# Alternating the score products of the long rows between two softmax maps in a decoder layer

## The diff under test

For the first 16 units too, both maps' scores are now made by one function, which alternates between the maps product by product; it waits for both score slots before its first product, and both masks come at its end. In iterations 0 to 13 the first four weight blocks of unit u are turned ahead of the scores of unit u+2. The later iterations keep their order.

```diff
-            def scores(u, m):
+            def both_scores(u):
                 n = UNITS[u][0] + 1
-                slot_free(u, m)
+                slot_free(u, 0)
+                if not one_bank(u):
+                    slot_free(u, 1)
                 for c0 in range(0, n, 4):
                     c1 = min(n, c0 + 4)
-                    dst = score_tile(u, m, P * n)[:, P * c0:P * c1].rearrange("p (k n) -> p k n", n=P)
-                    for i, (w, moving) in enumerate(parts(u, m, c0)):
-                        pe.matmul(dst, w, moving, start=(i == 0), stop=(c1 < n and i == 2))
-                mask(u, m)
+                    for i in range(3):
+                        for m in range(2):
+                            dst = score_tile(u, m, P * n)[:, P * c0:P * c1].rearrange("p (k n) -> p k n", n=P)
+                            w, moving = parts(u, m, c0)[i]
+                            pe.matmul(dst, w, moving, start=(i == 0), stop=(c1 < n and i == 2))
                 mask(u, 0)
                 mask(u, 1)
...
-            for u in range(2):
-                for m in range(2):
-                    scores(u, m)
+            both_scores(0)
+            both_scores(1)
             for u in range(H * T):
-                for group in range(2):
-                    if u + 2 < H * T and not one_bank(u + 2):
-                        scores(u + 2, group)
-                    elif u + 2 < H * T and group == 0:
-                        both_scores(u + 2)
...
+                wide = u + 2 < BIG
+                if wide:
+                    turn_weights(u, 0)
+                if u + 2 < H * T:
+                    both_scores(u + 2)
...
+                if not wide:
+                    turn_weights(u, 0)
+                if UNITS[u][0] // 4:
+                    turn_weights(u, 1)
                 if u:
                     values(u - 1)
```

More of the change, by code:

```diff
@@ L1498, in slot_free @@
                     pe.wait_ge(exp_done, last_in_slot(u, m))
-            def scores(u, m):
-                n = UNITS[u][0] + 1
-                slot_free(u, m)
-                for c0 in range(0, n, 4):
-                    c1 = min(n, c0 + 4)
-                    dst = score_tile(u, m, P * n)[:, P * c0:P * c1].rearrange("p (k n) -> p k n", n=P)
-                    for i, (w, moving) in enumerate(parts(u, m, c0)):
-                        pe.matmul(dst, w, moving, start=(i == 0), stop=(c1 < n and i == 2))
-                mask(u, m)
             def both_scores(u):
@@ L1514, in both_scores @@
                 slot_free(u, 0)
-                for i in range(3):
-                    for m in range(2):
-                        w, moving = parts(u, m, 0)[i]
-                        pe.matmul(score_tile(u, m, P * n).rearrange("p (k n) -> p k n", n=P), w, moving,
-                                  start=(i == 0), stop=False)
+                if not one_bank(u):
+                    slot_free(u, 1)
+                for c0 in range(0, n, 4):
+                    c1 = min(n, c0 + 4)
+                    for i in range(3):
[3 more added lines that the diff above has]
+                            pe.matmul(dst, w, moving, start=(i == 0), stop=(c1 < n and i == 2))
                 mask(u, 0)
@@ L1591, in project_out @@
                 project_part(t, b, range(KD), bank(4 + b))
-            for u in range(2):
-                for m in range(2):
-                    scores(u, m)
+            both_scores(0)
+            both_scores(1)
             for u in range(H * T):
-                for group in range(2):
-                    if u + 2 < H * T and not one_bank(u + 2):
-                        scores(u + 2, group)
-                    elif u + 2 < H * T and group == 0:
-                        both_scores(u + 2)
[L1603 to L1608, removed]
+                wide = u + 2 < BIG
[3 more added lines that the diff above has]
+                    both_scores(u + 2)
+                if part_turned(u):
+                    turn_part(*part_turned(u))
+                if u >= FIRST_OUT:
+                    early_out(*out_step(u))
+                if not wide:
+                    turn_weights(u, 0)
+                if UNITS[u][0] // 4:
+                    turn_weights(u, 1)
                 if u:
```

## What the kernel has to compute

```python
def diff_attention(q, k, v, lam):      # q, k: (B, S, 4 heads, 2 maps, 64); S = 1024
    def block(args):                   # 128 queries at a time
        q_blk, i = args
        s = jnp.einsum('bhmqd,bhmkd->bhmqk', q_blk, kt, preferred_element_type=jnp.float32)
        mask = key_pos[None, :] <= q_pos[:, None]
        s = jnp.where(mask, s, NEG_INF)
        p = jax.nn.softmax(s, axis=-1)
        a = p[:, :, 0] - lam * p[:, :, 1]
        return jnp.einsum('bhqk,bhkv->bhqv', a.astype(vt.dtype), vt)
```

## The kernel as it stood

| what | before |
|---|---|
| median of 3 runs | 1223.02 us (1222.55 to 1228.86) |
| the profiled execution | 1222.74 us, span 1220.9 us |
| scores of the long rows on PE | first at 272.8 us, last at 362.5 us of the span |
| one iteration with 8 blocks at the lower clock (from 291.54 us, start to start of map 0's products) | 11.1 us |
| one iteration with 7 blocks (from 308.46 to 314.31 us) | 5.85 us |
| one iteration with 5 blocks (from 350.35 to 355.01 us) | 4.66 us |
| six score products of a 5-block row, one map | 1.17 us |
| start of the first turn of four blocks to start of the next score product (7 blocks) | 0.54 us |
| start of a mask product to start of the maximum that it releases | 0.27 us |

### Its profile

One profiled execution on the slowest core, in us unless ns is written; L12 is line 12 of the kernel. 1 busy time (PEld: TensorE's weight loads), 2 busy tenths in 40 slices (PEclk: granted clock), 3 DMA queues, 4 the chain that ended last, 5 costly groups with the idle time before them and its releaser, 6 DMA issues.

```text
span 1220.9 us, 15188 instructions
## 1 busy us (share of the span) xinstructions
PE 1095.4 (90%) x5344; PEld 897.4 (73%) x5345; DVE 825.3 (68%) x797; ACT 666.8 (55%) x803; POOL 361.1 (30%) x450
## 2 busy tenths in 40 slices
PE   5999999969997899962899999999999999999930
PEld 4888888846885678862688888888888888888820
DVE  5422136665676443359489899888898898988826
ACT  5222122133675443232378778777787877878720
POOL 4038039930275433102021312222122112222110
PEclk9999999995998999985899999999999999999975
DMA  8211110030010010151699999999999999999729
GB/s 282 85 45 51 52 43 9 1 138 17 19 35 19 19 36 35 70 225 38 256 356 381 386 387 381 391 409 385 400 403 373 390 382 386 370 367 364 281 95 395
DMA packets 66572, 267.37 MB, mean 219 GB/s; under 512 B 15073, under 2 KB 15713, under 8 KB 49633
## 3 DMA queue, kind: packets, MB, share of 16 engines
q1 hardware_dynamic: 55584, 245.82, 52.6%
q0 software_dynamic: 9792, 16.80, 3.7%
q10 hardware_dynamic: 1152, 4.19, 0.8%
HBM read 259.96 MB, written 25.69 MB: 234 GB/s over the span
## 4 chain that ended last, share of the span: by engine, by line
PE 82%; DVE 7%; POOL 4%; ACT 2%; DMA 2%; issue 2%; POOLq 0%; SPq 0%; ACTq 0%; DVEq 0%
PE ps L1543 12%; PE ps L1545 12%; PE ps L1544 12%; PE ps L1696 10%; PE ps L1417 7%; PE ps L1701 5%; PE ps L1427 5%; PE ps L1429 5%; PE ps L1428 5%; PE ps L1508 4%; PE ps L1538 2%; POOL rp L575 1%; POOL inv L537 1%; DVE h L1408 1%; PE ps L1632 1%
## 5 line engine op out<-in xcount | busy, mean ns | idle before, releaser
L720 ACT ACTIVATE ew_hi<-ew_raw 128x2048 fp32r<-128x2048 f32 x198 | 374.2, 1914 | 74.6 <-DMA ew_raw<-in_expert_w_up 45.3
L1336 DVE TENSOR_TENSOR ew_lo<-ew_raw,ew_hi 128x2048 fp32r<-128x2048 f32 x132 | 296.2, 2288 | 31.0 <-ACT ew_hi L720 30.3
L1543 PE MATMUL ps<-ew_hi,xT_hi 128*128 128x512 f32 x528 | 210.6, 399 | 7.1 <-DVE ew_lo L1336 4.8
L1545 PE MATMUL ps<-ew_hi,xT_lo 128*128 128x512 f32 x528 | 207.2, 393 | 0.0
L1544 PE MATMUL ps<-ew_lo,xT_hi 128*128 128x512 f32 x528 | 206.8, 392 | 0.0
L1343 DVE TENSOR_TENSOR ew_lo<-ew_raw,ew_hi 128x2048 fp32r<-128x2048 f32 x66 | 150.0, 2291 | 23.6 <-ACT ew_hi L720 23.5
L659 POOL COPY idx<-slots 128x1 int32 (+1 forms) x33 | 42.0, 1273 | 291.7 <-ACT y L720 291.7
L1427 PE MATMUL ps<-w_hi,hn_lo 128*128 128x512 f32 x320 | 125.6, 393 | 0.8 <-DVE w_lo L1021 0.8
L1428 PE MATMUL ps<-w_lo,hn_hi 128*128 128x512 f32 x320 | 124.9, 390 | 0.0
L1429 PE MATMUL ps<-w_hi,hn_hi 128*128 128x512 f32 x320 | 124.8, 390 | 0.0
L1543 PEld LDWEIGHTS ps<-ew_hi,xT_hi 128*128 128x128 f32 x528 | 100.1, 190 | 27.6 <-issue 5.0
(11 more groups left out here) (255 smaller groups left out, 1867.4 us busy)
## 6 DMA issues: line engine op xcount, KB each, us to landing
ew_raw<-in_expert_w_gate SPq DMA_DIRECT2D x66, 1024.0 KB, 7.8
ew_raw<-in_expert_w_up SPq DMA_DIRECT2D x66, 1024.0 KB, 8.6
ew_raw<-in_expert_w_down SPq DMA_DIRECT2D x66, 1024.0 KB, 7.2
w_raw<-in_w_in SPq DMA_DIRECT2D x40, 256.0 KB, 2.7
yin<-expert_rows SPq DMA_DIRECT2D x8, 1024.0 KB, 12.2
xin<-in_x SPq DMA_DIRECT2D x8, 512.0 KB, 8.4
wo_raw<-in_w_out SPq DMA_DIRECT2D x1, 4096.0 KB, 12.9
h<-in_x SPq DMA_DIRECT2D x8, 512.0 KB, 3.4
```

The lines of the kernel that those rows point to most:

```text
L720: return nc.scalar.activation(dst, src, ACT.Copy)
L1336: dve.tensor_tensor(ew_lo[:, c, :], ew_raw[:, c, :], ew_hi[:, c, :].bitcast(F32), ALU.subtract)\
L1543: pe.matmul(dst, hi, w_hi, start=first, stop=False)
L1545: return pe.matmul(dst, lo, w_hi, start=False, stop=last)
```

## A guess before measuring

The prediction took PE as the bound in the long rows before, and a closed loop through DVE after. From 1223 us: +6 loop, -3 8-block units, +4 lower clock, giving 1230 us, range 1218 to 1242.

## Measured

Slower: a run takes 0.64% more time than it did.

The changed kernel took 1233.22 us (median of 17 runs, 1229.63 to 1237.82), the kernel before 1223.38 us over the same 17 rounds (1221.31 to 1230.90). The ratio is 1.0064, with a 95% interval of 1.005 to 1.0079: slower by 0.64%, about 8 us. The profiled execution took 1231.63 us, with a span of 1229.9 us.

What follows compares the result with a forecast made beforehand.

Steps and rivals of the forecast that it cites:

- TensorE (PE) bound the stage before, and alternation shortens its work: Long rows: PE busy all 20 of 20 us; alternating cuts a 7-block unit's scores from 2.84 to an estimated 1.45 us.
- Most of the gain would be lost to the order's loop: Long rows: turn before scores closes a loop through DVE, 6.2 us per 7-block iteration against 5.85; adds about 6 us.
- The 8-block units gain 3 us: 8-block units, PE-bound at the lower clock: 11.1 us an iteration to about 8.6, partly given back waiting for the first exponential.
- 4 us for a lower clock: PE idles about 2 of every 6.2 us; half clock for a third of the time doubles looped scores and turns.

## Afterwards

### Why the prediction was right or wrong

**The main cause.** The kernel became slower (1233.22 against 1223.38 us, ratio 1.0064) because turning the weights ahead of the scores puts scores, maxima and combination in one closed loop: a unit's scores wait for the turn of another unit's weights, the turn for the combination on VectorE (DVE), that combination stands in DVE's order behind the maxima of the unit whose scores were made last, and those wait for its scores. (A unit is one head of 128 queries; a 7-block iteration is one whose rows are seven key blocks long.) Two pairs of runs show it. With the turn moved ahead and nothing alternated, the kernel took 1242.61 us (ratio 1.0117) and a 7-block iteration 6.5 us instead of 5.85. With both maps alternated and one exponential on ScalarE (ACT) moved earlier, the kernel took 1210.22 us (ratio 0.988) with the turn behind the scores and 1230.87 us (1.0037) with the turn ahead of them.

In the profile the twelve iterations from the combination of unit 2 to that of unit 14 took 12.4 us more than before. 5.0 us of it is the loop itself, 4.9 us are three waits in it of DVE for GpSimd, and 2.5 us are left, which I put down to the lower clock. The 8-block units ahead of them gave back 1.9 us and all that follows 1.5 us, so the span grew by 9.0 us. The loop is not the only obstacle: with the alternation alone and the turn behind the scores, the kernel took 1228.44 us (ratio 1.0015, not to be told from the kernel before), and its twelve iterations took 69.5 us, held by a second loop over ACT. In the changed kernel without the waits for GpSimd they took 68.7 us, so against the alternation alone it is these waits and the clock that made the change slower in these iterations, and not the length of its loop.

**TensorE (PE) bound the stage before, and alternation shortens its work: right.** PE fell from 20.0 to 13.8 us of busy time in a window of 20 us, and by 21 us in the whole. The page "TensorEngine Tiling (Array Packing)" of the Trainium skill says, in "Gotcha 1: PSUM Pressure", that row tiles may not use one PSUM bank at the same time; no run here tried one bank. In the long rows each map has a slot of its own, before the change too; new is that both slots must be free at the first product, and that is the source of the next point.

**Most of the gain would be lost to the order's loop: right in size, incomplete as an explanation.** I forecast iterations of 6.2, 5.7 and 5.25 us for 7, 6 and 5 blocks; undisturbed ones took 6.2, 5.75 and 5.3. I forecast 6 us more over twelve iterations; where nothing else disturbed the loop (GpSimd's subtractions delayed), it was 5.0 us (68.7 against 63.7). But I took it that the alternation would pay once this loop was open, and expected 1208 to 1219 us for it alone. It took 1228.44 us. Alternated scores need two score slots at their first product, and the second is freed by one more exponential on ACT. That closes a second loop: scores and turn 2.2 us, copy 0.5, exponential 1.0, copy 0.5, exponential and handover 1.3, 5.4 us for 7 blocks, and up to 6.2 where a weight copy or sums of squares stand in it. With that exponential moved ahead of the copy, and the turn behind the scores, the kernel took 1210.22 us (ratio 0.988), and 58.1 us for the twelve iterations; the same move in the changed kernel left its 6.2 us as they were, and the whole at 1230.87 us. So the change as built had two obstacles, and each alone was enough to hold the gain back.

**The 8-block units gain 3 us: roughly right.** The combination of unit 2 began 1.9 us earlier than before and that of unit 3 3.1 us earlier. The second unit's scores did wait for the first exponential, with PE idle for 2.5 us. Counted from the first score product, the combination of unit 2 came after 25.7 us, against 27.4 before.

**4 us for a lower clock: the term that failed.** The sum behind it does not come out: scores and turn in the loop, 1.45 and 0.54 us, doubled in a third of the twelve iterations are 8 us, or about 6 us if a third of the time is meant. What was there beyond the loop, 7.4 us, has about that size, but it was mostly another thing. Three times GpSimd (POOL) subtracted a block of output weights (2.35 us) while DVE came to the combination's factor of 128x1. The factor took 1.81, 1.86 and 1.91 us instead of 0.22, 4.9 us in all, each time ending with the subtraction. I had taken the combination as a constant 1.60 us, because before DVE had started first in these places: one such subtraction then started 0.39 us behind DVE's row pass and was itself stretched to 2.98 us. The clock's own part was about 2.5 us (12.4 us more in the twelve iterations, less 5.0 for the loop and 4.9 for the waits), and the clock fell after two of the three waits. With the subtractions delayed until the combination was done, all three factors were back at 0.22 us, the clock was granted in full from 310 to 370 us, and the twelve iterations were 7.4 us shorter. In the whole time the gain was about 2 us by the medians, and the intervals of the two ratios (1.0035 and 1.0064) overlap, so what these waits are worth at the end is not settled. In that run's profile 5.6 us came back in the later stages, partly at the lower clock.

The forecast of 1230 us was thus near the measured 1233.22, with one term too large for what was seen (the clock), one missing (DVE held off by GpSimd, 4.9 us), and the rest near its size. That it came so near is in part luck: the clock's term stood in for the missing one, and the second loop, which I had not seen, did not count because the first one bound.

### What to carry to other kernels

Before a step is moved ahead of another on an in-order engine, write down the loop that it closes, across all engines, with each row's time: it sets the iteration even where every engine stays a third idle. When two pieces of work are interleaved, they take the later of their two releases; look for what can be done on the releasing engine to free the second buffer sooner, since here the move on top of the interleaving was worth 1.3%, and the interleaving without it nothing; the move without the interleaving was not tried. In a closed loop every small operation counts, also the contention on it that slack hid before.

### What the runs showed of the hardware

Score products on partitions 0 to 63 and 64 to 127 ran in pairs: pairs of 512 columns began 0.23 us apart, as single products did, so a second map cost nothing while they alternated.

The combination's factor, a DVE operation of 128x1 with two SBUF inputs, took 1.86 us instead of 0.22 while a GpSimd subtraction was running, and when DVE had started first, GpSimd's took 2.98 us instead of 2.35. A maximum that read PSUM and a reciprocal with one SBUF input ran beside the same subtraction at their usual 0.95 and 0.15 us. This agrees with the Trainium skill, page "SBUF — State Buffer", section "Who interferes with whom": a DVE instruction with two SBUF inputs contends with a GpSimd one that reads SBUF, and issue order decides which of the two is blocked.

TensorE's granted clock fell from 2.4 to 1.2 GHz in the midst of the long rows where PE had been idle for 1.03 us and, 1.8 us of work later, for 2.06 us (0.80 in the window from 340 to 350 us). After waits of the same lengths in unit 5, 1.05 and 2.06 us with 2.05 us of work between, it had stayed full (1.00 from 310 to 330 us). With the longest waits gone it held at full speed from 310 to 370 us, through iterations that still idled PE a quarter of the time or more (7.0 to 8.0 us busy in 10).
